# Hybrid convolution and pooling block, 8 cores: one plain column pair of the output projection in place of two

## The diff under test

In the output projection only u = 0 is plain, and u = 1 is done in seven products as well. The plain blocks go in another order, the ring of four copy buffers starts at another buffer, and the tables and stores follow. Square number 3 (the fourth) of the next input moves from step 3 to step 4. The eight weight conversions are asked for at steps 4, 6, 7, 8, 10, 11, 12 and 13, where they were asked for at 3, 4, 5, 7, 8, 9, 11 and 12. In the GpSimd program of pass 1 the output units 3 to 7 are marked as used one turn of the loop later, ahead of the gate/up loads.

```diff
--- before.py
+++ after.py
@@ -133,7 +133,7 @@
 GROUPS = [[(f, kind) for f in order for kind in ("g", "u")]
           for order in (list(range(22)), list(range(STD_F + 1, 20)) + list(range(STD_F)) + [20, 21])]
 NG = [len(order) for order in GROUPS]
-N_PLAIN = 2
+N_PLAIN = 1
 OUT_PLAIN = [(par, i) for par in range(2) for i in range(2 * N_PLAIN)]
 OUT_SEQ = list(OUT_PLAIN)
 for _u in range(N_PLAIN, 9):
@@ -143,17 +143,17 @@
         OUT_SEQ += [(0, 2 * _u), (1, 2 * _u)]
 OUT_POS = {par_i: n for n, par_i in enumerate(OUT_SEQ)}
 N_MO = 10
-SIDE_A = {2: [0, 1], 3: [4, 5, 6], 4: [10, 11, 12], 5: [16, 17, 18], 6: [22, 23, 24], 7: [27, 28, 29, 30, 31]}
-SIDE_B = {2: [2, 3], 3: [7, 8, 9], 4: [13, 14, 15], 5: [19, 20, 21], 6: [25, 26], 7: []}
+SIDE_A = {1: [], 2: [0, 1], 3: [4, 5, 6], 4: [10, 11, 12], 5: [16, 17, 18], 6: [22, 23, 24], 7: [27, 28, 29, 30, 31]}
+SIDE_B = {1: [], 2: [2, 3], 3: [7, 8, 9], 4: [13, 14, 15], 5: [19, 20, 21], 6: [25, 26], 7: []}
 SIDE_BUFS = [0, 1, 2, 3, 4, 5, 0, 1, 2, 3, 6, 7, 8, 9, 10, 11, 4, 5, 0, 1, 2, 3, 6, 7, 8, 9, 10, 11, 4, 5, 0, 1]
-NX_STEPS = [2, 2, 3, 3] + list(range(4, 16))
+NX_STEPS = [2, 2, 3, 4] + list(range(4, 16))
 NX_AT = {s: [n for n in range(KC) if NX_STEPS[n] == s] for s in range(16)}
 MIX_A = {1: 1}
 MIX_M = {4: 4, 6: 6, 8: 8, 10: 9, 12: 10, 14: 11}
 MIX_B = {0: 0, 1: 2, 3: 3, 5: 5, 7: 7}
 MIX_OUT = {"heads": 12, "pools": 13, "sums": 14, "unit": 15}
 CHAIN_AT = {2 + 3 * n // 2: n for n in range(KC)}
-CONV_OUT_AT = [3, 4, 5, 7, 8, 9, 11, 12]
+CONV_OUT_AT = [4, 6, 7, 8, 10, 11, 12, 13]
 FS = 14
 KS = 7
 N_SEVEN = 8
@@ -281,7 +281,7 @@

         bank_ring, sq_ring, sc_ring = Ring(range(8)), Ring(range(4)), Ring((4, 5))
         gt_ring = Ring((0, 1, 2, 3, 4, 5, 6, 9))
-        ot_ring = Ring((0, 1, 4, 5))
+        ot_ring = Ring((4, 5, 0, 1))
         dp_ring = Ring(range(6))
         rings = [bank_ring, sq_ring, sc_ring, gt_ring, ot_ring, dp_ring]

@@ -780,25 +780,21 @@
                 pool_mm(p, 14)
                 block(0, 1, first)
                 pool_stats(p, 14)
-                block(0, 2, first)
+                block(1, 0, first)
                 pool_mm(p, 15)
-                block(0, 3, first)
+                block(1, 1, first)
                 pool_stats(p, 15)
-                for i in range(4):
-                    block(0, i, last)
-                block(1, 0, first)
+                for par, i in OUT_PLAIN:
+                    block(par, i, last)
                 if p == 0:
                     squares_stat(1)
-                for i in range(1, 4):
-                    block(1, i, first)
-                for i in range(4):
-                    block(1, i, last)
                 for u in range(N_PLAIN, 8):
                     st, z = ("out", p, u), u % 2
                     a = bank("oa", p, u)
                     unit_ready(st)
                     product(a, quad(st, 0), xgk(32), True, ("oP1", p, u))
-                    out_stat(p, u - 2)
+                    if u >= 2:
+                        out_stat(p, u - 2)
                     b = bank("ob", p, u)
                     q.wait_ge(dv.sem, dv.at("oS1", p, u))
                     q.wait_ge(dv.sem, dv.at("oT", p))
@@ -1306,7 +1302,7 @@
                 for n, (par, i) in enumerate(OUT_PLAIN):
                     if n == 2 and p == 1:
                         chain_square(0, MIX_OUT["pools"])
-                    if n == 4 and p == 0:
+                    if n == 3 and p == 0:
                         next_rsqrt(1)
                     q.wait_ge(mm.sem, mm.at("out", p, par, i))
                     mixed_evac(p, par, i, ps("out", p, par, i)[:], ("bank", "out", p, par, i))
@@ -2256,12 +2252,11 @@
                 for u in range(8):
                     if p == 1 and u == 4:
                         gone.add(("mix",))
-                    if p == 1 or u < 3:
+                    if u < 3:
                         done(("out", p, u))
                     elif u >= 4:
                         done(("out", p, u - 1))
-                if p == 0:
-                    done(("out", p, 7))
+                done(("out", p, 7))
             for p in range(2):
                 if p == 1:
                     done(*[("std", p, STD_F, z) for z in range(2)])
@@ -2432,8 +2427,6 @@
                     store_mo(p, n)
                 if p == 0:
                     load_sides(0)
-                for n in range(4, 8):
-                    store_mo(p, n)
                 if p == 1:
                     store_x1(0, 14)
                 n = len(OUT_PLAIN)
@@ -2444,7 +2437,8 @@
                         n += 2
                     elif p == 1:
                         store_x1(0, 15)
-                    load_sides(SIDE_A[u][-1] + 1)
+                    if SIDE_A[u]:
+                        load_sides(SIDE_A[u][-1] + 1)
                     store_mo(p, n)
                     store_mo(p, n + 1)
                     n += 2
```

## The computation

```python
h = rms_norm(x, ln_mix_pre)
gate_b, gate_c, u, v = split(h @ w_in, [1024, 2048, 3072])
y_conv = rms_norm_per_head(gate_b * conv3_causal(gate_c * u))            # 8 heads x 128
y_pool = rms_norm_per_group(pooled_window_mean(v) @ pool_w) * pool_scale  # windows 2, 4, 8, 16
mix_out = concat(y_conv, y_pool) @ w_out                                  # 2048 x 2048
x = x + rms_norm(mix_out, ln_mix_post)
hf = rms_norm(x, ln_ffn_pre)
x = x + rms_norm((silu(hf @ w_gate) * (hf @ w_up)) @ w_down, ln_ffn_post)
```

## Where the time went without the edit

| | |
|---|---|
| Time, median of 3 runs | 2390.47 us (2389.86 to 2391.49) |
| Profiled execution, its own time / span | 2396.0 us / 2394.4 us (slowest core, 7) |
| TensorE matmul busy | 2320.9 us, 97%, 11163 matmuls |
| VectorE / ScalarE busy | 1402.3 us, 59% / 709.5 us, 30% |
| TensorE's waits on core 7, largest | ScalarE's writes to F 12.3 us in 6; VectorE's writes to XG 11.4 us in 2; ScalarE's to tt 9.5 us in 14 |
| DMA, share of 16 engines, 100:120 us and 720:730 us | 1.03 and 1.02 |

### One profiled run, no edit

One profiled execution on the slowest core, in us unless ns is written; L12 is line 12 of the kernel. 1 busy time (PEld: TensorE's weight loads), 2 busy tenths in 40 slices (PEclk: granted clock), 3 DMA queues, 4 the chain that ended last, 5 costly groups with the idle time before them and its releaser, 6 DMA issues.

```text
span 2394.4 us, 31834 instructions; the slowest of 8 cores (2386.2 to 2394.4 us)
## 1 busy us (share of the span) xinstructions
PE 2320.9 (97%) x11163; PEld 1063.3 (44%) x11163; DVE 1402.3 (59%) x2052; ACT 709.5 (30%) x1266; POOL 135.8 (6%) x233
## 2 busy tenths in 40 slices
PE   6989999999998999999999999999999999999996
PEld 2444444444443444444444444444444444444445
DVE  6757765888866676664456324664545454552237
ACT  2334444343453233332221111222222222201133
POOL 0000000000000000000000000101000000000002
PEclk9999999999999999999999999999999999999998
DMA  9899578884697887897876857698544444456666
GB/s 222 152 165 162 131 236 205 190 186 134 217 259 184 184 166 165 184 150 120 122 111 134 157 147 249 144 154 130 95 88 88 88 88 89 80 120 133 192 198 141
DMA packets 91756, 368.75 MB, mean 154 GB/s; under 512 B 9936, under 2 KB 15312, under 8 KB 71632
## 3 DMA queue, kind: packets, MB, share of 16 engines
q0 software_dynamic: 31760, 218.64, 53.3%
q1 hardware_dynamic: 59840, 148.09, 18.9%
HBM read 473.65 MB, written 82.31 MB: 232 GB/s over the span
## 4 chain that ended last, share of the span: by engine, by line
PE 85%; DMA 6%; DVE 5%; issue 2%; ACT 1%; SPq 0%; DVEq 0%; POOL 0%; ACTq 0%; POOLq 0%
PE bank L74 85%; DMA F<-yT 2%; DVE F L80 2%; DMA F<-xt 2%; DVE XG L80 1%; DMA yT<-XG 1%; ACT F L77 1%; DVE unit L80 1%; ACT tt L77 1%; DMA unit<-wst_in 0%; DVE XG L86 0%; DVE F L86 0%; SPq L92 0%; DVE tt L80 0%; DVE bank L80 0%
## 5 line engine op out<-in xcount | busy, mean ns | idle before, releaser
L74 PE MATMUL bank<-XG,unit 128*128 128x512 bf16 x7568 | 1663.0, 380 | 19.3 <-DVE XG L86 11.4
L74 PEld LDWEIGHTS bank<-XG,unit 128*128 128x128 bf16 x7568 | 740.4, 98 | 916.3 <-issue 31.9
L77 ACT ACTIVATE tt<-bank 128x512 f32<-128x512 f32 (+2 forms) x641 | 380.6, 596 | 1055.6 <-PE bank L74 881.6
L74 PE MATMUL bank<-F,unit 128*128 128x512 bf16 (+1 forms) x2928 | 625.6, 370 | 12.7 <-ACT F L77 10.1
L74 PEld LDWEIGHTS bank<-F,unit 128*128 128x128 bf16 x2928 | 286.1, 98 | 334.3 <-issue 19.0
L80 DVE TENSOR_TENSOR unit<-unit 128x1024 bf16<-128x1024 bf16 (+3 forms) x598 | 376.8, 667 | 49.4 <-PE bank L74 31.3
L80 DVE TENSOR_TENSOR bank<-bank,tt 128x512 f32<-128x512 f32 x196 | 137.0, 699 | 384.7 <-PE bank L74 382.8
L80 DVE TENSOR_TENSOR tt<-bank,tt 128x512 f32<-128x512 f32 x156 | 107.7, 690 | 184.2 <-PE bank L74 183.9
L80 DVE TENSOR_TENSOR F<-F 128x1024 f32<-128x1024 f32 (+9 forms) x172 | 139.6, 820 | 20.8 <-ACT F L77 4.0
L80 DVE TENSOR_TENSOR F<-bank,tt 128x512 bf16<-128x512 f32 (+1 forms) x139 | 96.1, 691 | 57.6 <-PE bank L74 48.6
L92 POOL DMA_DIRECT2D unit<-wst_gu x88 | 47.6, 541 | 996.0 <-PE bank L74 995.6
(11 more groups left out here) (70 smaller groups left out, 652.5 us busy)
## 6 DMA issues: line engine op xcount, KB each, us to landing
unit<-wst_gu POOLq DMA_DIRECT2D x88, 1024.0 KB, 10.7
unit<-wst_in POOLq DMA_DIRECT2D x32, 1024.0 KB, 12.2
unit<-wst_dp POOLq DMA_DIRECT2D x32, 896.0 KB, 10.4
F<-xt SPq DMA_DIRECT2D x51, 512.0 KB, 11.4
unit<-wo_bf POOLq DMA_DIRECT2D x16, 1024.0 KB, 7.5
mod<-F SPq DMA_DIRECT2D x64, 256.0 KB, 6.0
F<-mod SPq DMA_DIRECT2D x32, 512.0 KB, 11.7
unit<-wq_bf POOLq DMA_DIRECT2D x16, 1024.0 KB, 12.0
```

The lines of the kernel that those rows point to most:

```text
L74: return self.engine.matmul(out, **kw) if self.engine is not None else Nothing()
L77: return self.engine.activation(**kw) if self.engine is not None else Nothing()
```

## A guess before measuring

TensorE was taken to bound the kernel, its few waits deciding. Minus 7, plus 3.5, plus 1 gave 2.5 to 3 us less: 2387.5 us, with 2378 to 2398 holding it 8 times in 10.

## Measured

Slower: a run takes 0.51% more time than it did.

The changed kernel is slower: 1.0051 of the time before, 95% interval 1.0035 to 1.0067, against 2389.86 to 2391.49 us before. Its two runs took 2400.46 and 2407.62 us, 2404.0 us in the middle. In every time of this document the runs in which one die ran at a lower clock are left out. The profiled execution had a span of 2406.1 us on its slowest core, 11.7 us more than before, and the cores lie 18 us apart (2388.1 to 2406.1 us) where they lay 8.2 us apart before.

The account below looks back on a forecast made before the run.

Parts of the forecast that it names:

- What the seven products wait for: Output projection, pair 1: operand sums come no earlier; in pass 0 products on sums could start about 301, start at 307.2.
- ScalarE's copy in pass 1: Output projection of pass 1: the copy for pair 1 stands behind a residual square whose input is ready at 646.05 us.
- The delay of pair 2 in pass 1: Output projection: pair 2 at 654.7 us where it began at 648.0, and 9 us late with the lowered clock.
- the end of pass 1: DMA queues, not TensorE, set it; TensorE's 8.96 us wait for late loads absorbs most delay, about 1 us stays.
- the strongest way to the other side: Later square merely moves the wait, pass 1's delay is not absorbed: 2399 us; slower by over 0.2% got 0.25.
- Pass 0: Its output projection: pair 2 starts 1.6 us later, some 2 us more if the clock drops; counted as plus 3.5 us.
- the square and the conversions of pass 0: Early pass 0: with one conversion fewer ahead, the load ScalarE's square awaits lands sooner, gaining 7 of 9.5 us.
- The clock: TensorE after waits in the output projection: lowered clock adds some 2 us in pass 0; pass 1's 9 us includes it.

## Review

### Why the prediction was wrong

**The main cause of the slowdown** is that in pass 1 the output projection's pair 1 (column pair u = 1) is done in seven products. From the last pooled heads of that pass TensorE needs 28.1 us to pair 2, where it needed 18.9 us, and then has 1.7 us of pair 1 still to do. With pass 1 alone put back to two plain pairs the kernel took 1.0009 of the time before (0.9995 to 1.0022), while the whole change took 1.0051 (1.0035 to 1.0067) and on another chip 1.0060 (1.0046 to 1.0074). And when one of the two waits there was removed, by a residual step that came behind pair 1's sums and copies, pair 2 began 4.7 us sooner and the time fell by 5.6 us beside the unaltered change (3.8 us on the mean core).

**What the seven products wait for was right.** I had said that the operand sums come no earlier, because VectorE makes them after the last pooled heads. On core 7 the last sum of pass 0 ends at 303.3 us (306.5 before, the whole core being 3.2 us ahead), TensorE is through its first product at 299.4, and it waits 4.63 us; in pass 1 it waits 4.85 us. Also right was that ScalarE's copy in pass 1 stands behind a residual square: 3.16 us. The delay of pair 2 in pass 1, which I had put at 9 us, was 9.3 us.

**The step that failed** is the end of pass 1. I had said that the DMA queues, not TensorE, set that end, so that of 9 us of delay about 1 us would stay. Of 11.0 us, 7.8 us stayed on the mean core of the profiled execution, and 15.6 and 14.1 us on the two worst cores, which set the time. Two things were wrong in that step. I read one core for all: a wait of 8.96 us at the start of gate/up stood on core 7 only, and on the other seven cores the kernel before waited 4.6 to 6.9 us in one of the last pairs, so there was less to absorb a delay than I had counted. And the wait for side loads is not a fixed moment. Those loads (the residual that is normed for gate/up) went out later as well: on core 2 the last one at 718.57 us in place of 706.15, and it was used at 744.08; on all eight cores the first one went out 3 to 11 us later, and the last one 6 to 14 us later on seven (on core 4, where pass 1 began 3 us sooner, 4 us sooner). Sending six of them ahead filled the queues (share 0.83 in place of 0.24 from 660 to 670 us) and left the time at 1.0045 of that before (1.0031 to 1.0059). Why the last loads follow the pairs so closely was argued from the order of the program and not tried.

An end of pass 1 that absorbs nothing was the strongest way to the other side that I had named, together with a later square that gains nothing. I gave it too little weight, and its 2399 us does not come out of my own terms: 2390.5 us with 3.5 and 9 us lost and nothing gained is 2403 us. That this is near the 2404.0 us measured is luck, since the square and the conversions did gain.

**Terms that were mis-sized.** For both passes I took the start of pair 2 as the measure of the delay and forgot that one of pair 1's seven products comes after it, 8 matmuls or 1.7 us per pass. Pass 0 cost 4.9 us where I had 3.5. For the square and the conversions of pass 0, both asked for later, I had counted 7 us; they gave 3.8 us at the start of pass 0's projection, and alone they made the kernel 3.5 us faster. The square of step 5 in pass 0 needs a load that is issued behind a square that now came a step later, and TensorE still waited 5.6 to 6.6 us for it with the new tables alone, where the old tables on the same chip gave 5.8 to 8.3 us. Another part of the gain is a wait of 1.4 us near 102 us that became 0.25 us.

**The clock** was right in kind and too small in pass 1: I had allowed some 2 us, and it cost 4.5. Core 7's windows in the changed kernel (busy time of TensorE, its weight loads, VectorE, ScalarE and GpSimd, then the granted clock, DMA share and GB/s):

```profile
640.00:650.00 10.00, 4.23 (x10) 1.33 (x11) 9.58 (x13) 2.03 (x3) 0.00 (x0) 0.57 1.01 339
650.00:660.00 10.00, 10.00 (x36) 4.02 (x35) 6.24 (x10) 3.36 (x6) 0.00 (x0) 0.75 0.23 90
```

Before the change both windows had 1.00; 0.57 and 0.75 are means of stretches at half the clock (1.2 GHz) and at the full one (2.4 GHz). Behind the waits of 4.85 and 3.16 us two products of 8 matmuls took 3.57 us each and a third 3.01, where 1.89 is usual: 1.7, 1.7 and 1.1 us, together 4.5 us on a delay of 11. The Trainium skill's "TensorE: Matmul & The Clock Gate", part 1, says that half the clock is the default state and that activity of the array lifts it; the trace agrees, as the same matmuls run at half speed right after the engine stood still and at full speed once it has worked.

### What to carry to other kernels

Fewer matmuls help only where the operands of the cheaper form are ready: plain work in front of a transformed product is also the time in which its sums are made, so compare the moment at which TensorE would arrive with the end of the last sum before taking that work away. Do not count on a later wait for data to absorb a delay unless the loads behind that wait start at a moment which the delay leaves alone; look for the issue of each load and what it waits for. Before a wait is counted on, look for it on every core: here the row that was to absorb the delay stood on one core of eight. Judge such a change on all cores too: the profiled cores differed by 18 us, and the slowest two set the time.

### What the runs showed of the hardware that I had not expected

The queues' share says little of how soon a load lands. From 690 to 730 us the share was 0.97 to 1.02 on every core of both kernels. Yet the side loads of the stretch from 700 to 730 us took, in the median of a core, 9.5 us from issue to landing on cores 0 and 2 of the kernel before, 12.0 to 18.2 us on five others and 22.3 us on core 7, the one core that waited long at the start of gate/up. In the changed kernel the medians were 17.9 to 21.3 us on all eight. The number of weight loads of 1 MB that GpSimd issued between 700 and 730 us does not explain it: it was two on every core before and two or three in the changed kernel, and with two the medians ran from 9.5 to 22.3 us. The Trainium skill's "DMA: Bandwidth & Descriptors", section "Issuing engines are not separate DMA queues", says that transfers issued by SyncE and GpSimd run on the same 16 engines and interleave. The traces fit that, but what makes the side loads land late on one core and early on another stays open.

The spread between cores grew with the whole change: the slowest core was 7.2 us over the mean core (3.6 us before) on the chip that ran the unaltered change a second time, over 5 and 13 runs. With the old tables of pass 0 and the new projection it did not grow (4.5 us, and 4.5 us before on that chip), but there all cores were slow. The waits at the start of gate/up ran from 0.4 to 9.6 us in one execution of one program. What makes one core draw the long wait stays open.
